# Gates and branch products with tokens on the partitions, and a turned sum ahead of the output projection

## The edit

Gates and branch products put tokens on the partitions: the 128x128 block of activations is now stationary, and 512 weight columns move. Two gate jobs form a pair that fills two banks (one for each half of the tokens), each accumulated over both jobs; the two tanh of a pair run in the step of its second job. Two branch products form a pair in the same way, with two weight parts, one product for each half of the tokens. The sum stays in the buffer of the first gate, and TensorE turns it in four groups of four 128x128 transposes; ScalarE and VectorE write its high and low halves from PSUM.

```diff
-        gate = [buf(AT_GMB, KC, T), buf(AT_GSW, KC, T), buf(AT_GME, KC, T)]
-        merged = buf(AT_MERGED, KC, T)
+        gate = [buf(AT_GMB, TT, D), buf(AT_GSW, TT, D), buf(AT_GME, TT, D)]
...
+            def row_product(o, x_high, x_low, w_hi, w_lo, first, last):
+
+                mm(o, x_high, w_hi, first, False, skip_group_check=True)
+                mm(o, x_low, w_hi, False, False, skip_group_check=True)
+                return mm(o, x_high, w_lo, False, last, skip_group_check=True)
+
             def project_c(j):
                 name, i = C_JOBS[j]
                 if j >= 2:
                     pe.wait_ge(c_act, j - 1)
-                if C_LATE <= j < C_LATE + 2:
-                    pe.wait_ge(br_used, j - C_LATE + 3)
+                if j == C_LATE:
+                    pe.wait_ge(br_used, 3)
...
+                if name == "gate":
+                    n = 2 * pair_c(j)
+                    pe.wait_ge(w_lo_set, N_SPLIT1 + n + 2)
+                    for t in range(TT):
+                        if t and i % 2 == 0:
+                            pe.wait_ge(c_act, j)
+                            if j == C_LATE:
+                                pe.wait_ge(br_used, 4)
+                        tok = slice(P * t, P * t + P)
+                        for c in range(2):
+                            w_hi, w_lo = part_hi(n + c), part_of(n + c, ring_r)
+                            for kk in range(2):
+                                k = 4 * (i % 2) + 2 * c + kk
+                                last = row_product(ps[:, (t + 1) % 2, :], x_hi[:, k, tok], h_lo[:, k, tok],
+                                                   row_of(w_hi, kk), row_of(w_lo, kk), k == 0, k == KC - 1)
+                            if t:
+                                last.then_inc(part_mm, 1)
+                        if t == 0 and i % 2:
+                            last.then_inc(first_rows, 1)
                     return
...
-            def branch(n, tiles=((0, 0, 4), (1, 0, 4))):
+            def branch(n, first=0, end=4):
...
-                pe.wait_ge(w_lo_set, N_SPLIT1 + part + 1)
+                pe.wait_ge(w_lo_set, N_SPLIT1 + part + 2)
                 if n >= 2:
                     pe.wait_ge(br_used, n - 1)
-                for c, first, end in tiles:
-                    if b == 2 and end == 4:
-                        pe.wait_ge(o_lo_set, 4)
-                    for k in range(first, end):
-                        last = split_product(ps[:, branch_bank(n), T * c:T * c + T], w_hi[:, k, P * c:P * c + P],
-                                             w_lo[:, k, P * c:P * c + P], o_hi[b][:, k, :], o_lo[b][:, k, :], k == 0, k == 3)
-                if tiles[-1][0] == 1:
-                    last.then_inc(part_mm, 1)
+                if b == 2 and end == 4:
+                    pe.wait_ge(o_lo_set, 4)
+                tok = slice(P * t, P * t + P)
+                for k in range(first, end):
+                    last = row_product(ps[:, branch_bank(n), :], o_hi[b][:, k, tok], o_lo[b][:, k, tok], w_hi[:, k],
+                                       w_lo[:, k], k == 0, k == 3)
+                if end == 4:
+                    if t:
+                        last.then_inc(part_mm, 2)
+                    else:
+                        last.then_inc(first_rows, 1)
+
+            def turn_merged(i):
+
+                half, t = i // 2, i % 2
+                pe.wait_ge(mg_set, 4 + i + 1)
+                if half:
+                    pe.wait_ge(mg_lo_set, t + 1)
+                for c in range(4):
+                    at = 512 * half + P * c
+                    last = nc.tensor.transpose(ps[:, 2 + t, P * c:P * c + P], gate[0][:, t, at:at + P], ident)
+                last.then_inc(turn_mm, 1)
...
                 if a == N_C:
-                    branch(8, ((0, 0, 3),))
-
-            branch(9, ((0, 0, 3),))
+                    branch(8, 0, 3)
+
+            branch(9, 0, 3)
             for n in (8, 9):
-                branch(n, ((0, 3, 4), (1, 0, 4)))
-            for n in (10, 11):
-                branch(n)
+                branch(n, 3, 4)
+            branch(10)
+            for t in range(TT):
+                turn_merged(t)
+            branch(11)
...
                 for t in range(TT):
+                    pe.wait_ge(mg_lo_set, 2 * (k // 4) + t + 1)
                     last = token_rows(n, t, 4 + 2 * t, x_hi, merged_lo, k, k == 0, False)
                 last.then_inc(part_mm, 1)
+                if k == 0:
+                    for t in range(TT):
+                        turn_merged(2 + t)
...
                 if c_filler(a) is not None:
                     split_hi(pair_c(c_filler(a)) + 1)
-                    copy_c(c_filler(a))
+                    if C_JOBS[c_filler(a)][0] != "gate":
+                        copy_c(c_filler(a))
+                    elif C_JOBS[c_filler(a)][1] % 2:
+                        copy_c(c_filler(a) - 1)
+                        copy_c(c_filler(a))
...
             for i in range(4):
-                if i >= 2:
-                    split_hi_part(2 * J_OUT + i)
-                act.wait_ge(mg_set, 4 + i + 1)
-                A(x_hi[:, 2 * i:2 * i + 2], merged[:, 2 * i:2 * i + 2], ACT.Copy).then_inc(mg_hi_set, 1)
+                if i == 2:
+                    split_hi(J_OUT + 1)
+                act.wait_ge(turn_mm, KC + i + 1)
+                at = slice(P * (i % 2), P * (i % 2) + P)
+                A(x_hi[:, 4 * (i // 2):4 * (i // 2) + 4, at], ps[:, 2 + i % 2, :].rearrange("p (a b) -> p a b", a=4),
+                  ACT.Copy).then_inc(mg_hi_set, 1)
...
             merge(7)
             output_lo(3)
-            for n in range(8, 12):
+            for n in (8, 9):
                 split_lo_part(branch_part(n) + 2)
-                if n == 11:
-                    split_lo_part(2 * J_OUT + 2)
+            for n in (8, 9):
                 merge(n)
-                if n >= 9:
-                    merged_low(n - 9)
-            split_lo_part(2 * J_OUT + 3)
-            merged_low(3)
+            split_lo_part(2 * J_OUT)
+            merge(10)
+            for i in range(2):
+                merged_low(i)
+            split_lo_part(2 * J_OUT + 1)
+            merge(11)
+            split_lo(J_OUT + 1)
+            for i in range(2, 4):
+                merged_low(i)
```

More of the change, by code:

```diff
@@ L303, in build @@
         mem_in, bgu_in, bdn_in = sem("mem_in"), sem("bgu_in"), sem("bdn_in")
-        scratch_out, bias_in, sw_bias_in = sem("scratch_out"), sem("bias_in"), sem("sw_bias_in")
+        scratch_out, bias_in = sem("scratch_out"), sem("bias_in")
         dve_chain = sem("dve_chain")
@@ L337, in build @@
         kvw_in = {"k": sem("keys_in"), "v": sem("values_in")}
+        first_rows = sem("first_rows")
         c_sc, c_max, c_exp, c_sink, c_p = sem("c_sc"), sem("c_max"), sem("c_exp"), sem("c_sink"), sem("c_p")
@@ L531, in build @@
             u = V_IN + C_UNIT[name] if name != "gate" else V_IN + 6 + i // 2 + int(i // 2 >= GATES_FIRST)
-            PARTS += [(u, 2 * P if name == "kvsw" else 512, 2 * (i % 2) + c) for c in range(2)]
+            width = {"kvsw": 2 * P, "gate": None}.get(name, 512)
+            PARTS += [(u, width, 2 * (i % 2) + c) for c in range(2)]
         PARTS += [(V_BR[n // 4], None, n % 4) for n in range(4, 12)]
@@ L576, in done, with first_rows_gate, first_rows_branch @@
             return 2 * j + 2
+        def first_rows_gate(u):
+            return u + 1 if u < GATES_FIRST else u + 3
+        def first_rows_branch(n):
+            return n // 2 + (GATES_FIRST + 1 if n < 4 else 7)
         def step_c(a):
@@ L760, in _ @@
             pool.wait_ge(c_max, 8)
-            bias_loads(pool, 1, sw_bias_in)
+            bias_loads(pool, 1, bias_in)
         @block.tensor
@@ L1357, in project_c @@
                     last.then_inc(part_mm, 2)
+                    return
+                if name == "gate":
[17 more added lines that the diff above has]
+                            last.then_inc(first_rows, 1)
                     return
@@ L1420, in branch_bank @@
                 return (n + 1) % 2
-            def branch(n, tiles=((0, 0, 4), (1, 0, 4))):
-                b = n // 4
+            def branch(n, first=0, end=4):
+                b, t = n // 4, n % 2
                 if n in (0, 1):
@@ L1430, in branch @@
                     pe.wait_ge(o_lo_set, b + 1)
-                part = branch_part(n)
-                w_hi = part_hi(part).rearrange("p k n -> p (k n)").rearrange("p (k n) -> p k n", k=4)
-                w_lo = part_of(part, ring_r).rearrange("p k n -> p (k n)").rearrange("p (k n) -> p k n", k=4)
-                pe.wait_ge(w_lo_set, N_SPLIT1 + part + 1)
+                part = branch_part(n - t)
+                at = part % HI_PARTS
+                w_hi = w_high[:, at:at + 2].rearrange("p c k n -> p c (k n)").rearrange("p c (k n) -> p k c n", k=4)
@@ L1435, in branch @@
```

(50 more changed lines are left out.)

## What the kernel has to compute

```python
proj = h @ w_in[l]                      # h is (256, 1024); three gates of 1024 columns each
(q_mb, k_mb, v_mb, q_sw, k_sw, v_sw, q_me, g_mb, g_sw, g_me) = jnp.split(proj, cuts, axis=-1)
...
merged = (jax.nn.sigmoid(g_mb) * (o_mb @ w_branch_moba[l])
          + jax.nn.sigmoid(g_sw) * (o_sw @ w_branch_swa[l])
          + jax.nn.sigmoid(g_me) * (o_me @ w_branch_mem[l]))
x = x + rmsnorm_2(merged @ w_out[l], norm_mix_post[l])
```

## The kernel as it stood

| | us |
|---|---|
| median of 3 runs | 1593.29 (1593.17 to 1593.39) |
| profiled execution, own time | 1593.98 |
| profiled execution, span | 1591.9 |
| TensorE matmul busy | 1545.8 (97%) |
| VectorE busy | 587.1 (37%) |
| ScalarE busy | 459.4 (29%) |
| TensorE, 1190 to 1220 us | 29.31 of 30 |
| TensorE, 1280 to 1310 us | 30.00 of 30 |
| TensorE, 1340 to 1370 us | 28.23 of 30 |

### One profiled run, no edit

One profiled execution on the slowest core, in us unless ns is written; L12 is line 12 of the kernel. 1 busy time (PEld: TensorE's weight loads), 2 busy tenths in 40 slices (PEclk: granted clock), 3 DMA queues, 4 the chain that ended last, 5 costly groups with the idle time before them and its releaser, 6 DMA issues.

```text
span 1591.9 us, 22760 instructions
## 1 busy us (share of the span) xinstructions
PE 1545.8 (97%) x9527; PEld 923.8 (58%) x9527; DVE 587.1 (37%) x1123; ACT 459.4 (29%) x920; POOL 30.8 (2%) x42
## 2 busy tenths in 40 slices
PE   6999999999999999999999999999999999999998
PEld 4886764333333344433434433333399998899987
DVE  3858642021111111111211101102166567768774
ACT  3436631011101101101101101101154556565553
POOL 0210000000000000000000000000010100000000
PEclk9999999999999999999999999999999999999999
DMA  9518789999999999999999999999984633544530
GB/s 386 226 54 371 282 324 421 410 424 427 433 433 433 430 428 432 432 430 429 432 433 430 431 428 426 433 429 420 424 284 159 199 136 129 191 153 183 189 132 27
DMA packets 31855, 528.30 MB, mean 332 GB/s; under 512 B 3611, under 2 KB 4771, under 8 KB 7284
## 3 DMA queue, kind: packets, MB, share of 16 engines
q1 hardware_dynamic: 30144, 522.09, 78.6%
q0 software_dynamic: 1072, 3.41, 1.0%
q10 hardware_dynamic: 548, 1.45, 0.2%
HBM read 525.86 MB, written 1.09 MB: 331 GB/s over the span
## 4 chain that ended last, share of the span: by engine, by line
PE 76%; DMA 15%; DVE 6%; ACT 1%; issue 1%; SPq 0%; POOL 0%; DVEq 0%; ACTq 0%; POOLq 0%
PE ps L767 74%; DMA ring<-in_w_down 13%; DMA ring<-in_first 2%; PE ps L917 1%; DVE ring_r L2102 1%; PE ps L1171 1%; DVE ring_r L2503 1%; PE ps L1164 1%; DVE mx L2220 0%; ACT w_high L1861 0%; DVE ring_r L2264 0%; PE ps L1398 0%; DVE arena L2170 0%; DVE arena L2169 0%; ACT w_high L1588 0%
## 5 line engine op out<-in xcount | busy, mean ns | idle before, releaser
L767 PE MATMUL ps<-ring,arena 128*64 128x512 f32 (+1 forms) x3840 | 708.9, 533 | 18.1 <-DMA ring<-in_w_down 11.1
L767 PEld LDWEIGHTS ps<-ring,arena 128*64 128x64 f32 (+1 forms) x3840 | 235.9, 132 | 434.0 <-issue 407.9
L767 PE MATMUL ps<-arena 128*128 128x128 f32 (+8 forms) x1732 | 300.4, 406 | 4.1 <-DVE arena L2537 1.5
L767 PE MATMUL ps<-arena_r,w_high 128*128 128x256 f32 x1552 | 283.8, 285 | 1.0 <-DVE arena L2603 1.0
L767 PEld LDWEIGHTS ps<-arena 128*128 128x128 f32 (+3 forms) x1732 | 173.0, 174 | 132.9 <-issue 121.5
L767 PEld LDWEIGHTS ps<-arena_r,w_high 128*128 128x128 f32 x1552 | 242.1, 192 | 5.7 <-issue 3.0
L2406 DVE TENSOR_SCALAR arena<-ps 128x512 f32<-128x512 f32 x32 | 22.1, 692 | 567.0 <-PE ps L767 567.0
L767 PE MATMUL ps<-arena_r,ring_r 128*128 128x256 f32 x776 | 219.5, 283 | 0.0
L2503 DVE TENSOR_TENSOR ring_r<-ring,w_high 128x1024 fp32r<-128x1024 f32 x132 | 156.9, 1221 | 85.6 <-ACT w_high L1861 85.5
L767 PEld LDWEIGHTS ps<-arena_r,ring_r 128*128 128x128 f32 x776 | 148.7, 192 | 0.0
L1861 ACT ACTIVATE w_high<-ring 128x1024 fp32r<-128x1024 f32 x132 | 133.8, 1053 | 29.6 <-PE ps L767 29.6
(11 more groups left out here) (252 smaller groups left out, 1088.7 us busy)
## 6 DMA issues: line engine op xcount, KB each, us to landing
ring<-in_w_gate_up SPq DMA_DIRECT2D x57, 4096.0 KB, 19.1
ring<-in_w_down SPq DMA_DIRECT2D x27, 4096.0 KB, 17.9
ring<-in_second SPq DMA_DIRECT2D x32, 2048.0 KB, 8.3
ring<-in_first SPq DMA_DIRECT2D x17, 2048.0 KB, 14.5
ring<-in_w_gate_up SPq DMA_DIRECT2D x28, 1024.0 KB, 11.2
ring<-in_w_down SPq DMA_DIRECT2D x20, 1024.0 KB, 15.6
arena<-in_memory SPq DMA_DIRECT2D x4, 1024.0 KB, 14.5
ring<-in_first SPq DMA_DIRECT2D x4, 512.0 KB, 11.7
```

The lines of the kernel that those rows point to most:

```text
L767: return nc.tensor.matmul(out_, lhsT, rhs, start=start, stop=stop, **kw)
```

## Forecast, written ahead of the run

TensorE was taken to bound 1185 to 1325 us, VectorE and ScalarE the chain from 1323 us. A gain of 3.8 us, less a tail 0.8 us longer, made 3.0 us shorter: 1590.4 us, range 1588.7 to 1592.9.

## Timing with the edit

The kernel needs nearly the same time, 0.14% more.

The changed kernel is slower by a little: 1596.47 us against 1593.78 us (medians of 20 runs each). The ratio, taken over all runs and so not the quotient of the two medians (1.0017), is 1.0014 with an interval of 1.0008 to 1.0020. The profiled execution took 1597.02 us, its span is 1595.0 us against 1591.9 us before.

The account below looks back on a forecast made before the run.

Parts of the forecast that it names:

- The price of a move: TensorE matmuls: 0.12 us per 256 columns, 0.2267 us per 512; 864 short moves become 432 long, saving 5.8 us at most.
- ten gate jobs (3.2 us) and four branches (0.6 us) shorten the bound part by 3.8 us: Between 1185 and 1325 us, where TensorE matmuls are 94.9% of the chain of waits, the change saves 3.8 us.
- The step that took the tail for 0.8 us longer: Behind 1358.81 us: moves save 1.6 us, transposes cost 1.8 us, new waiting at the tenth product 0.6 us.
- a fixed start, 1358.81 us: Start of TensorE's 11.37 us on the chain; 87 short moves (10.4 us) behind it become 39 long ones (8.8 us).
- The transposes: Sixteen 128x128 transposes added on TensorE, two taking 0.22 us, cost 1.8 us, all charged to the tail.
- The strongest way to end slower: Paired tanh and one bank less ahead stall TensorE about 0.7 us in each of six pairs, tail 1 us worse: 1594.5 us.

## Looking back

### Why the prediction was wrong

Predicted were 1590.4 us, 3.0 us faster than before, within 1588.7 to 1592.9; the likeliest case (chance 0.52) was a time within 0.2% of before. Measured were 1596.47 us, 2.7 us slower than before (1593.78). That is within 0.2%, but on the other side of the time before, and 3.6 us above the range.

**The main cause** is the rule for the weights. A branch product of 512 moving columns needs both parts of its weights split into high and low, one of 256 columns only the first. VectorE splits the second part 1.2 us later, and at the end of the attention steps it is VectorE and ScalarE that set the pace. TensorE waited 2.13 us ahead of product 8 (of 0 to 11), which stands before the values of the last attention step, and 1.18 us ahead of product 10. With these products taken in halves of 256 columns again, each waiting for its own part, and all else as in the change, the kernel took 1593.78 us: the level of before (1593.70), 2.7 us less than the whole change. That experiment took three things away at once: the wait, the longer work ahead of the last values, and the half clock. No run takes the first two away singly, so their shares below are read from traces and not from times. The kernel also did not come out below before: against the gates' gain of 1.8 us stand the two groups of transposes (0.87 us each), which it keeps.

The traces, lined up by one ScalarE copy ahead of the attention steps (at 1197.68 us in both), show a lead of 2.27 us after the first eighteen attention steps and a lag of 3.1 us at the second chunk of the output projection. The swing is 5.4 us, and its parts are:

- 1.8 us: product 8 starts late, behind the second weight part. It started 158.67 us behind the copy before; with the lead kept that would have been 156.40, and it was 158.23. The merge that frees its bank had kept the lead (done at 1353.96 us, before at 1356.22).
- 1.0 us: nine long moves (512 columns) of product 8 stand ahead of the last values, 2.25 us at full clock against 1.23 us for nine short ones (256 columns).
- 1.6 us: the same nine moves at 1.2 GHz took 3.81 us. With the idle time filled with unused matmuls they took 2.25 us.
- 1.0 us: from those values to the second chunk. Up to the first matmul of the output projection 39 long moves for 87 short ones (1.6 us less) stand against one group of transposes (0.87 us) and a wait of 1.18 us for weights, where before there was one of 0.56 us for a merge; 0.2 us remain. The second group of transposes, behind the first chunk, adds 0.8 us.

Point by point:

- **The price of a move was right.** Six moves of 512 columns take 1.36 us and three of 256 take 0.36 us; the changed kernel shows 0.68 us for three long ones. So 5.8 us of TensorE's time, for 864 short moves that become 432 long ones, was the right upper bound. The Trainium skill, "TensorE: Matmul & The Clock Gate", section "Wait — 56ns, not 53.3ns?", states for back-to-back matmuls at full clock a start-to-start time of N ÷ 2.4 GHz plus about 2.5 ns (N is the number of moving columns). By that a pair of short moves would lose only 2.5 ns to a long one; this trace shows 240 against 226.7 ns, a loss of 13.3 ns, and the measurement decides.
- **The step "ten gate jobs (3.2 us) and four branches (0.6 us) shorten the bound part by 3.8 us" was mis-sized.** It measured 2.27 us, 1.5 us less. The gate jobs alone gave 1.81 us, and a step with one went from 7.18 to 6.91 us, 0.27 and not 0.32 us. One gate job also had to wait 0.58 us for the second part of its weights. The four branch products gave the rest, about 0.4 us. The price of a matmul held; that a job could always start when TensorE came to it did not.
- **The step that took the tail for 0.8 us longer, with "I estimate 0.6 us of new waiting", failed, and with it the sum.** The traces show 5.4 us in place of the 0.8 us: of the 6.1 us between the predicted 3.0 us faster and the 3.1 us slower of the traces, 4.6 us lie here and 1.5 us in the step above. The need for both parts was seen for product 10 only, and judged there as a small wait (1.18 us measured, where before there had been one of 0.56 us). Product 8 has the same need, at a worse place, and its wait was put at nothing. The tail was taken as a count of moves behind a fixed start, 1358.81 us. But that start itself hangs on the last attention values, and those on product 8 ahead of them. The list of TensorE's waits for weight splits has 5.8 us from 1160 to 1375 us; the 2.5 us of them that lie ahead of these two waits did not make the loss (the 0.58 us among them cut the gain), for with the halves of 256 columns they were still there, and the loss was gone.
- **The transposes were priced right.** Two groups of eight, 0.87 us each, make the 1.8 us of the prediction. Without them the kernel took 1595.29 us, 1.2 us less than the whole change by the medians and 1.7 us less in the traces.
- **The strongest way to end slower named the wrong place.** It had each of six gate pairs stall TensorE for 0.7 us, by the paired tanh and the shared banks, with a tail 1 us worse, and gave 1594.5 us. (Six times 0.7 us plus 1 us less the 3.0 us gained is 2.2 us, so its own terms give about 1595.5 us.) That the measured time lies nearer to it than to the forecast is luck. With the gate jobs alone changed, the kernel took 1591.94 us against 1593.70 (ratio 0.9987, 0.9978 to 0.9996): that half of the change gains. The branch products and transposes alone took 1598.46 us (ratio 1.0027, 1.0017 to 1.0037): that half carries the whole loss. In both kernels gates and branch products stand in different layouts, so only their times count.

Not settled is how often the clock falls. In the three traces with an idle time of 2.13 to 2.15 us ahead of product 8 it fell, but filling that time moved the median of the runs by only 0.6 us, within the interval. The mean granted clock of the single runs points to falls in some runs at least: of the 40 runs of the three kernels with this idle time nine have 0.995 or 0.996, and of the 79 runs of the kernels without it whose clock is listed, 46 of them of the kernel before, none is under 0.997. In the changed kernel the five runs at 0.995 or 0.996 took 1596.94 to 1598.54 us, the other fifteen 1594.30 to 1597.02 us.

### What to carry to other kernels

A wider moving operand also widens what a job must wait for: list, for every job, the last producer of each operand before and after, and look there where the other engines and not TensorE set the pace. Work that stands ahead of a small dependent step (here the values of the last attention step) can cost its full length in everything that hangs on that step: 1.56 us saved there arrived whole at the output projection. So try short pieces there and long ones elsewhere. A list of waits does not give the loss by its sum: of 5.8 us of waits for weights, 2.5 us stayed in the kernel that was back at the time of before. The two halves of such a change can be worth opposite amounts: with the gates alone changed the kernel took 1.8 us less than before. That is a time only: to use it, the gates would have to reach the layout of the branch products, and no run shows what that costs.

### What the runs showed of the hardware that was not expected

After 2.13 us in which TensorE stood idle, in the changed kernel, its granted clock was 0.50 (1.2 GHz) from about 1356 to 1359.5 us; the matmuls there were 0.43 us apart in place of 0.2267, and then it was 1.00 again. The same followed the same wait in the kernel with the branch products alone (2.13 us idle, 0.50 from 1357.5 to 1360.5 us) and in the one without the transposes (2.15 us idle, 0.50 from 1357.5 to 1360 us). Behind shorter idle times it stayed at 1.00: 0.43 and 0.56 us in the kernel before, 0.28 and 0.61 us in the one with halved products, 1.18 us in the changed kernel, and 1.43 us in the one with the branch products alone. With the 2.13 us filled it stayed at 1.00 too. The Trainium skill, "TensorE: Matmul & The Clock Gate", section "What's actually happening", names these two levels, 1.2 and 2.4 GHz; the traces agree, with 0.50 and 1.00. So a wait that looks like 2.1 us in the list of waits cost up to 3.7 us (2.13 and 1.56) in the trace.
